# RWKV's projections and HGRN's queries as three rounded passes

### Which function is being tuned?

```python
def hybrid_mixer(u, ...):                    # u: 256 tokens x 1024, f32; two layers
    p = u @ w_in
    pa, pb, pc, pg = ...                     # attention, RWKV, HGRN, gates
    y_a = diff_attention(...pa...) @ w_out_a # 4 heads of 2 x 64
    y_b = rwkv7_time_mix(pb, ...) @ w_out_b  # pb: r, k, v of 512 columns, and 288 low-rank ones
    y_c = hgrn2_mix(pc, ...) @ w_out_c       # pc: q, f, i, g of 512 columns
    g_a, g_b, g_c = jnp.split(jax.nn.sigmoid(pg), 3, axis=-1)
    return (g_a * y_a + g_b * y_b + g_c * y_c) @ w_out

def rwkv7_time_mix(p, mu, ...):
    p = p + (token_shift(p) - p) * mu
    ...
```

### What does the change do?

The five blocks (HGRN's queries, RWKV's low-rank block and blocks 1, 0, 2) are multiplied in three rounded passes. ScalarE writes the high parts of the weights, DVE the low parts; the high and low parts of `xT` (`xg_hi`, `xg_lo`) are made early in the attention. Each half of a block has its own arrival semaphore. The order in which each engine does the new work is that of the diff.

```diff
@@ SyncE
-                linear(w, HGRN_BLOCKS[:1])
-                linear(w, [RWKV_BLOCKS[b] for b in RWKV_ORDER])
+                for i in range(-1, len(RWKV_ORDER)):
+                    rwkv_block(l, i, w)
@@ TensorE, attend_diff
                 def hgrn_queries(half):
-                    w = Step(loads + pairs)
-                    if half == 0:
-                        pe.wait_ge(w_in[w.odd], DMA * (n.landed[w.odd] + 3 * pairs // 2 + 2))
                     pe.wait_ge(at_ev, pair_at(pairs - 1).n(2, 1 + half))
...
+                    rounded_half(l, -1, Step(loads + pairs), 512, half)
...
-                project_half(low_rank, 0)
+                rwkv_half(l, 0, 0)
                 turn_mixed(3)
-                project_half(low_rank, 1)
...
+                rwkv_half(l, 0, 1)
...
+            def rwkv_half(l, i, half):
+                pe.wait_ge(ln_ev, 2 * n.lin - 1 + half)
+                rounded_half(l, i, Step(n.load), RWKV_BLOCKS[RWKV_ORDER[i]][1], half)
...
+            def rounded_half(l, i, w, width, half):
+                x_part, w_part = {"hi": xg_hi, "lo": xg_lo}, {"hi": wproj_hi[w.odd], "lo": wproj_lo[w.odd]}
+                first = True
+                for of_x, of_w in (("hi", "hi"), ("lo", "hi"), ("hi", "lo")):
+                    for q in range(2 * half, 2 * half + 2):
+                        m = min(P, width - q * P)
+                        if m <= 0:
+                            continue
+                        for c in range(KC):
+                            if half == 0 and q == 0 and c % BC == 0:
+                                if (of_x, of_w) == ("hi", "hi"):
+                                    pe.wait_ge(rk_hi, rk_count(l, i, c // BC))
...
+                                elif of_x == "hi":
+                                    pe.wait_ge(rk_lo, rk_count(l, i, c // BC))
...
+                            last = nc.tensor.matmul(proj_ps[half][0:m, (q % 2) * SEQ:(q % 2 + 1) * SEQ],
+                                                    rounded(rk_part(w_part[of_w], i)[:, c, q * P:q * P + m]),
+                                                    rounded(x_part[of_x][:, c, :]), start=first,
+                                                    stop=of_w == "lo" and c == KC - 1, skip_group_check=True)
+                            first = False
+                last.then_inc(proj_done, 1)
@@ ScalarE, attend_diff
+                evac(0, 0)
+                evac(0, 1)
+                for half in range(2):
+                    chunks = slice(half * BC, (half + 1) * BC)
+                    nc.scalar.copy(rounded(xg_hi[:, chunks, :]), xT[:, chunks, :]).then_inc(*parts_hi.next("early"))
...
                 evac(3, 1)
+                queries = Step(loads + pairs)
+                round_rwkv(l, -1, queries, 0)
                 copy_qk(2)
+                round_rwkv(l, -1, queries, 1)
                 keep_queries(0)
                 copy_mixed(1)
                 copy_qk(3)
                 weights(2)
+                low_rank = Step(loads + pairs + 1)
+                round_rwkv(l, 0, low_rank, 0)
+                round_rwkv(l, 0, low_rank, 1)
                 copy_mixed(2)
                 keep_queries(1)
...
                 weights(3)
+                round_rwkv(l, 1, low_rank.plus(1), 0)
                 shift(0, 0)
                 copy_mixed(3)
+                round_rwkv(l, 1, low_rank.plus(1), 1)
                 shift(0, 1)
...
+            def round_rwkv(l, i, w, half):
+                act.wait_ge(rk_in[i % 2][half], rk_landed(l, i))
+                nc.scalar.copy(rounded(rk_part(wproj_hi[w.odd], i, half)),
+                               rk_part(wproj[w.odd], i, half)).then_inc(rk_hi, 1)
@@ DVE, attend_diff
                 turn_heads(0)
+                for half in range(2):
+                    chunks = slice(half * BC, (half + 1) * BC)
+                    v.wait_ge(*parts_hi.at(layer, "early", half))
+                    V.tensor_tensor(rounded(xg_lo[:, chunks, :]), xT[:, chunks, :], xg_hi[:, chunks, :],
+                                    ALU.subtract).then_inc(*parts_lo.next("early"))
...
                 turn_heads(3)
                 outputs(0)
+                queries = Step(n.load + pairs)
+                rest_of_rwkv(layer, -1, queries, 0)
+                rest_of_rwkv(layer, -1, queries, 1)
                 logits(2)
                 mix(2)
                 outputs(1)
                 logits(3)
+                low_rank = Step(n.load + pairs + 1)
+                rest_of_rwkv(layer, 0, low_rank, 0)
+                rest_of_rwkv(layer, 0, low_rank, 1)
                 mix(3)
                 outputs(2)
                 n.load += pairs
+                rest_of_rwkv(layer, 1, low_rank.plus(1), 0)
                 shift(layer, 0, 0)
                 shift(layer, 0, 1)
+                rest_of_rwkv(layer, 1, low_rank.plus(1), 1)
                 outputs(3)
...
+            def rest_of_rwkv(l, i, w, half):
+                v.wait_ge(rk_hi, rk_count(l, i, half))
+                V.tensor_tensor(rounded(rk_part(wproj_lo[w.odd], i, half)), rk_part(wproj[w.odd], i, half),
+                                rk_part(wproj_hi[w.odd], i, half), ALU.subtract).then_inc(rk_lo, 1)
@@ DVE, rwkv (ScalarE likewise, with round_rwkv)
                 for i in range(1, len(RWKV_ORDER)):
+                    following = Step(n.load + 2)
+                    if i < 3:
+                        rest_of_rwkv(l, i + 1, following, 0)
                     shift(l, i, 0)
+                    if i < 3:
+                        rest_of_rwkv(l, i + 1, following, 1)
                     shift(l, i, 1)
```

More of the change, by code:

```diff
@@ L520, in program, with rk_landed, rk_count, rk_part @@
         first_gate = modrow[:, 0, :].rearrange("p (t n) -> p t n", t=NT)
-        parts_hi = Events(sem("parts_hi"), ("x", 2), ("o0", 1), ("o1", 1), ("o2", 2), ("y", 4))
-        parts_lo = Events(sem("parts_lo"), ("o0", 1), ("x", 2), ("o1", 1), ("o2", 2), ("y", 4))
+        rk_in = [[sem(f"rwkv_in{odd}_{half}") for half in range(2)] for odd in range(2)]
+        rk_hi, rk_lo = sem("rwkv_hi"), sem("rwkv_lo")
+        def rk_landed(l, i):
+            return DMA * (3 * l + (i + 1) // 2 + 1 if i % 2 else 2 * l + i // 2 + 1)
+        def rk_count(l, i, half):
+            return 2 * (5 * l + i + 1) + 1 + half
+        def rk_part(x, i, half=None):
+            width = HGRN_BLOCKS[0][1] if i < 0 else RWKV_BLOCKS[RWKV_ORDER[i]][1]
+            part = x[:, 0:KC * width] if half is None else x[:, half * BC * width:(half + 1) * BC * width]
+            return part.rearrange("p (c n) -> p c n", n=width)
+        parts_hi = Events(sem("parts_hi"), ("early", 2), ("x", 2), ("o0", 1), ("o1", 1), ("o2", 2), ("y", 4))
+        parts_lo = Events(sem("parts_lo"), ("early", 2), ("o0", 1), ("x", 2), ("o1", 1), ("o2", 2), ("y", 4))
         def halves(x, m):
@@ L853, in linear, with rwkv_block @@
                     n.load += 1
+            def rwkv_block(l, i, w):
+                st = Step(n.load)
+                room(st)
+                lo, width = HGRN_BLOCKS[0] if i < 0 else RWKV_BLOCKS[RWKV_ORDER[i]]
+                src = w.rearrange("(c p) n -> p c n", p=P)
+                for half in range(2):
+                    sp.dma_start(rk_part(wproj[st.odd], i, half),
+                                 src[:, half * BC:(half + 1) * BC, lo:lo + width]).then_inc(rk_in[i % 2][half], DMA)
+                n.load += 1
             def gate_block(l, b, w, lo):
@@ L1559, in attend_diff @@
                 n.loaded(pairs, 3)
-                n.loaded(1, 2)
+                n.loaded(1, 0)
                 n.lin += 1
@@ L1564, in attend_diff @@
                 weigh(2)
-                low_rank = RWKV_BLOCKS[RWKV_ORDER[0]]
-                project_half(low_rank, 0)
+                rwkv_half(l, 0, 0)
                 turn_mixed(3)
-                project_half(low_rank, 1)
-                n.loaded(1, 2)
-                n.lin += 1
+                rwkv_half(l, 0, 1)
                 weigh(3)
@@ L1607, in project_half @@
                                                 stop=(c == KC - 1))
+                last.then_inc(proj_done, 1)
+            def rwkv_half(l, i, half):
+                pe.wait_ge(ln_ev, 2 * n.lin - 1 + half)
+                rounded_half(l, i, Step(n.load), RWKV_BLOCKS[RWKV_ORDER[i]][1], half)
+                if half == 1:
+                    n.loaded(1, 0)
+                    n.lin += 1
+            def rounded_half(l, i, w, width, half):
[10 more added lines that the diff above has]
+                                    pe.wait_ge(rk_hi, rk_count(l, i, c // BC))
+                                    if i < 0:
+                                        pe.wait_ge(*parts_hi.at(l, "early", c // BC))
+                                elif of_x == "hi":
+                                    pe.wait_ge(rk_lo, rk_count(l, i, c // BC))
+                                elif i < 0:
+                                    pe.wait_ge(*parts_lo.at(l, "early", c // BC))
```

(25 more changed lines are left out.)

### What did one profiled run look like?

One profiled execution on the slowest core, in us unless ns is written; L12 is line 12 of the kernel. 1 busy time (PEld: TensorE's weight loads), 2 busy tenths in 40 slices (PEclk: granted clock), 3 DMA queues, 4 the chain that ended last, 5 costly groups with the idle time before them and its releaser, 6 DMA issues.

```text
span 3635.2 us, 49871 instructions
## 1 busy us (share of the span) xinstructions
PE 3564.5 (98%) x19351; PEld 2881.2 (79%) x19351; DVE 2184.1 (60%) x2453; ACT 1530.4 (42%) x2049; POOL 1079.5 (30%) x583
## 2 busy tenths in 40 slices
PE   8999999999999999999999999999999999999999
PEld 6887888887888778888878787778878886787787
DVE  5665857666666357676666644555655545546654
ACT  4465444454344254443744433323444433223443
POOL 6800757503848207566028200001000000010000
PEclk9999999999999999999999999999999999999999
DMA  8745767646767347676457454331556554312563
GB/s 267 242 138 167 251 207 255 197 143 202 256 210 251 116 138 255 222 242 221 128 192 251 159 185 140 123 105 37 196 185 195 171 189 123 118 59 94 187 204 130
DMA packets 494729, 649.94 MB, mean 179 GB/s; under 512 B 17275, under 2 KB 394642, under 8 KB 494546
## 3 DMA queue, kind: packets, MB, share of 16 engines
q1 hardware_dynamic: 473508, 569.62, 48.2%
q0 software_dynamic: 19584, 75.50, 6.0%
q10 hardware_dynamic: 1454, 2.29, 0.2%
HBM read 646.29 MB, written 1.05 MB: 178 GB/s over the span
## 4 chain that ended last, share of the span: by engine, by line
issue 51%; POOLq 21%; PE 18%; POOL 7%; ACT 1%; DVE 1%; DMA 1%; ACTq 0%; SPq 0%; DVEq 0%
POOLq L682 8%; POOLq L684 7%; PE bank L1047 7%; POOLq L686 6%; PE bank L1605 4%; POOL mod_zone L689 3%; POOL modrow L689 2%; PE bank L1017 2%; PE bank L1024 1%; PE bank L1025 1%; PE bank L1026 1%; POOL modrow L671 1%; POOL mod_zone L671 1%; PE bank L1802 0%; DMA wproj<-in_ffn_w_gate_up 0%
## 5 line engine op out<-in xcount | busy, mean ns | idle before, releaser
L2716 DVE TENSOR_TENSOR wproj_lo<-wproj,wproj_hi 128x2048 fp32r<-128x2048 f32 x252 | 754.2, 2997 | 129.6 <-ACT wproj_hi L2115 129.6
L1047 PE MATMUL bank<-wproj_lo,x_hi 128*128 128x512 f32 x2112 | 536.8, 397 | 0.0
L1047 PE MATMUL bank<-wproj_hi,x_hi 128*128 128x512 f32 x2112 | 530.3, 393 | 5.8 <-DVE arena L2849 3.0
L1047 PE MATMUL bank<-wproj_hi,x_lo 128*128 128x512 f32 x2112 | 524.1, 390 | 0.0
L2164 ACT CAST actT_hi<-bank 128x512 fp32r<-128x512 f32 x132 | 77.5, 587 | 1044.2 <-PE bank L1075 1044.2
L2115 ACT CAST wproj_hi<-wproj 128x2048 fp32r<-128x2048 f32 x252 | 470.7, 1914 | 5.9 <-DMA wproj<-in_ffn_w_gate_up 4.8
L1047 PEld LDWEIGHTS bank<-wproj_hi,x_hi 128*128 128x128 f32 x2112 | 396.8, 189 | 95.1 <-issue 7.0
L1047 PEld LDWEIGHTS bank<-wproj_hi,x_lo 128*128 128x128 f32 x2112 | 396.4, 188 | 82.9 <-DVE x_lo L2783 1.0
L1047 PEld LDWEIGHTS bank<-wproj_lo,x_hi 128*128 128x128 f32 x2112 | 387.6, 188 | 77.9 <-ACT x_hi L2106 1.5
L2859 DVE TENSOR_TENSOR actT_lo<-bank,actT_hi 128x512 fp32r<-128x512 f32 x132 | 91.2, 691 | 565.3 <-ACT actT_hi L2164 565.3
L1024 PE MATMUL bank<-wdown_hi,actT_lo 128*128 128x512 f32 x1056 | 416.9, 395 | 2.4 <-DVE actT_lo L2859 2.4
(11 more groups left out here) (444 smaller groups left out, 5329.2 us busy)
## 6 DMA issues: line engine op xcount, KB each, us to landing
wproj<-in_ffn_w_gate_up SPq DMA_DIRECT2D x336, 512.0 KB, 6.1
wdown<-in_ffn_w_down SPq DMA_DIRECT2D x132, 1024.0 KB, 5.0
wproj<-in_ffn_w_gate SPq DMA_DIRECT2D x84, 512.0 KB, 5.2
wproj<-in_ffn_w_up SPq DMA_DIRECT2D x84, 512.0 KB, 6.5
wproj<-in_w_in SPq DMA_DIRECT2D x40, 1024.0 KB, 7.2
mod_zone<-in_mod_w POOLq DMA_DIRECT2D x36, 1024.0 KB, 5.8
modrow<-in_mod_w POOLq DMA_DIRECT2D x36, 1024.0 KB, 5.8
wproj<-in_sb_w_qkv SPq DMA_DIRECT2D x96, 256.0 KB, 4.4
```

What stands on the lines that cost most here:

```text
L1047: last = nc.tensor.matmul(proj_ps[t][:, :], rounded(x_part[of_x](c)[:, toks]), rounded(w_part[of_w][:, c, :]), start=start and c == 0, sto ...
L2716: V.tensor_tensor(rounded(wproj_lo[w.odd][:, cols]), src[:, cols], wproj_hi[w.odd][:, cols], ALU.subtract).then_inc(cols_lo, 1)
```

### How long did it take before?

| | us |
|---|---|
| median of 3 runs | 3637.51 (3633.08 to 3641.85) |
| the profiled execution | 3637.03 |
| its span | 3635.2 |
| TensorE matmul (PE) busy | 3564.5 (98%) |
| DVE busy | 2184.1 (60%) |
| ScalarE (ACT) busy | 1530.4 (42%) |
| plain f32 products of RWKV's blocks and of HGRN's second block (L1605), 608 records | busy 133.5 (126.2 + 7.3) |
| HGRN's query products (L1533), 128 records | busy 28.3 |

### What was expected?

The prediction took TensorE to bound these stretches: about 11.4 us a layer saved if nothing waited, but block 1 about 7.5 us late against 7.2 us returned, +0.3 us a layer; hence 3638 us, 3626 to 3652 in 8 of 10.

### What happened to the run time?

| | before | after |
|---|---|---|
| median, us (11 runs each) | 3635.28 (3629.72 to 3641.85) | 3642.23 (3639.62 to 3648.91) |
| span of the profiled execution, us | 3635.2 | 3640.4 |
| mean granted TensorE clock | 0.997 | 0.993 |

A forecast was written before the change was run, and what follows sets the result against it.

The forecast's parts named there:

- The price of a product: RWKV's and the queries' blocks: a rounded product of 256 columns takes 119 ns, three 357 ns, in place of 432 ns.
- Its way to slower: Rounded products of 256 columns: weight loads set about 140 ns each, 7.5 us a layer not given back, about 3653 us.
- The place of the wait: Attention: DVE subtracts the queries' low parts only after the first pair's output; the second scores stand behind the products on TensorE.
- Its length: Attention: third pair's logits move from 2311.08 to about 2318.4, DVE's chain slips 7.3 us, block 1 starts about 7.5 us late.
- What comes back: Behind the attention: RWKV's blocks 1, 0 and 2 give back 2.4 us each, 7.2 us a layer.
- the sum, +0.3 us a layer: Each layer: block 1's late start of about 7.5 us against 7.2 us given back; the time stays.
- three subtractions: DVE before the first token shift: the low-rank block's two shorter subtractions and one of block 1; shift ends near 2340.8.
- the 7.5 us: RWKV's block 1, at 2333.34 before: starts about 7.5 us late, behind the first token shift.
- the forecast of no change: Whole kernel: the gain is lost in the attention and the time stays, 3638 us; within 0.2%, chance 0.54.

### Why was the prediction right or wrong?

The main cause of the measured 7 us is the query block of HGRN. In three rounded passes and alone it makes the kernel 19.5 us slower (3653.59 against 3634.12 us), while RWKV's four blocks alone make it 10.3 us faster (3623.79 us). The query block loses because TensorE waits in the midst of the attention for low parts that DVE makes late, and because TensorE's clock falls to its lower level in these waits. In the change, the waits and what RWKV's blocks return nearly cancel (+7.3 and -6.8 us in the first layer at full clock); the lower clock adds 3.1 to 3.4 us a layer, and that is most of the 3.5 to 3.9 us that each layer lost.

Times below count from one point: TensorE's turn of the third head pair, just ahead of the query products. "The stretch" runs from there to the first product of HGRN's 512-column rows, behind RWKV's blocks; it took 83.23 us before.

- **The price of a product held.** The prediction scaled rounded products of 384 columns to 119 ns at 256 columns; at full clock they took 120 ns, so a block of 32 took 11.5 us in place of 13.8. Its way to slower, that weight loads set a pace of 140 ns, did not come.
- **The place of the wait held.** The prediction said that the queries' subtractions stand behind the first pair's output on DVE, that TensorE's first half of queries waits for them, and that the scores queued behind it delay the third pair's logits. The trace shows this chain. With the same two subtractions put ahead of the last pair's norm and turn, the kernel took 3632.93 us, 9.3 us less than the change.
- **Its length was too short.** The prediction let the third logits slip by 7.3 us and RWKV's block 1, the first behind the attention, start 7.5 us late. They slipped by 9.7 us and 9.2 us.
- **What comes back was too much.** The prediction let RWKV's blocks 1, 0 and 2 return 7.2 us a layer. Block 1 to the end of block 2 took 44.66 us, 50.00 before: 5.3 us.
- **The step that failed** is common to both: the sum, +0.3 us a layer, priced every product at full clock, also those behind the new waits. The granted clock fell to 0.50. Twelve low products, the turn and scores behind them, and block 1's first two passes ran 1.2, 0.75 and 1.5 us longer than at full clock, 3.4 us in all. With 88 extra products a layer that keep TensorE busy in these waits, the clock stayed at 1.00, the kernel took 3633.37 us, and the stretch was 0.45 and 0.40 us longer than before in the two layers; in the first, the third logits slipped by 7.7 us, block 1 started 7.3 us late, and 6.8 us came back. That is nearly the prediction's sum, and the missing term was the clock.
- **One term was not explained.** Between the third logits and block 1's first token shift the prediction named three subtractions, which take 4.7 us in the trace, but its times leave 3.0 us for them and do not say why. At full clock 2.3 us came: two waits of DVE in the kernel before, 1.05 us each, for the fourth pair's scores and for ScalarE, are gone there. So the 7.5 us was near the 7.3 of full clock, but the prediction does not show how it got there.

So the forecast of no change had the balance of wait and gain right, and lacked a term of 3.1 to 3.4 us a layer. The measured 3642.2 us lies inside its range of 3626 to 3652, but not where it saw the best chance (0.54, within 0.2%): it lies on the side that it gave a chance of 0.26, slower by over 0.2%, by little (0.22%, interval 0.14% to 0.30%).

### What carries over to other kernels?

A cheaper form of a product that needs another engine's preparation pays where that engine is ahead of TensorE, and costs where it stands behind that engine's own critical chain: cost each place by itself, since one change can hold both, here -10 us for RWKV's blocks and +19 us for HGRN's queries. Where work is added to an engine in program order, ask what already stands ahead of it and which queue behind the consumer will wait; two subtractions moved ahead of the steps that they had stood behind were worth 9 us. When a new wait on TensorE is forecast, price the products behind it at both clock levels: here 120 and 228 ns for the same one.

### What did the runs show of the hardware?

- A wait of 2 us can already be followed by the lower clock, but the wait's length alone doesn't tell. Behind 1.98 us without products, four products and 1.29 us more, the clock was 0.50 in the first hybrid layer of the kernel after; behind 1.98, four products and 1.53 us more it was 0.68 in the second. Behind the 1.96 us ahead of block 1 it was 0.79 and 0.60 in the two windows that follow (2.50 and 2.96 us, first layer). With RWKV's blocks alone, the same 1.96 us ahead of block 1 left it at 1.00, and so did 2.29 us of waiting in the attention of the kernel before.
- More products made the kernel faster: 88 products of no use in each layer (10.6 us at 120 ns) lay in waits, and the kernel took 8.9 us less than the change without them; in the traces the two stretches that hold these waits are 6.5 us shorter together.
- Products with 32 columns of weights had the pace of those with 128: the low-rank block's last eight take 0.91 us from start to start in the kernel after (2334.95 to 2335.86), 114 ns each, against 120.
